# Transposed inverse of each level by TensorE transposes, copied back with the next level's first product

### Which function is being tuned?

```python
kk = jnp.einsum('bnthk,bnshk->bnhts', k, k)
m = jnp.where(strict, beta_h[..., :, None] * kk * lmask, 0.0)
eye = jnp.eye(cl, dtype=f32)
t_inv = lax.linalg.triangular_solve(eye + m, jnp.broadcast_to(eye, m.shape),
                                    left_side=True, lower=True, unit_diagonal=True)
u = jnp.einsum('bnhts,bnshv->bnthv', t_inv, v * beta[..., None])
w = jnp.einsum('bnhts,bnshk->bnthk', t_inv, k * (beta * jnp.exp(gam))[..., None])
```

### Which lines change?

From level 2 on, DT is made anew as the transpose of DU: two TensorE transposes per stream stand ahead of the level's first products, in the same PSUM bank, and one ScalarE copy takes both to SBUF (DT and DY are neighbours now, so it writes 128x2x256 instead of 128x256). The second product for DT and VectorE's subtraction from DT are gone. At level 0 the product with the identity matrix becomes a transpose. The first products lie at column 256 of their bank.

```diff
-        DSET = [[wscr[:, at + 512 * i:at + 512 * (i + 1)] for i in range(9)] for at in (...)]
+        DSET = [[wscr[:, at + 512 * i:at + 512 * (i + 1)] for i in (0, 1, 2, 3, 4, 5, 7, 6, 8)] for at in (...)]
+        DTY = [v3(wscr[:, at + 512 * 5:at + 512 * 7], 2) for at in (PARTS * HALF - 9 * 512, 0)]
...
+                                for h in (2 * hs, 2 * hs + 1) if v > 1 else ():
+                                    o = (h % 2) * nt
+                                    pe.transpose(IBANK[i][hs][0:nt, o:o + nt], DU[0:nt, h * nt:(h + 1) * nt], ident[0:nt, 0:nt])
                                 for h in (2 * hs, 2 * hs + 1):
                                     c = slice(h * nt, (h + 1) * nt)
-                                    ins = mm(IBANK[i][hs][0:nt, (h % 2) * nt:(h % 2 + 1) * nt], DMB[0:nt, c],
-                                             DU[0:nt, c] if v else ident[0:nt, 0:nt])
+                                    o = 256 + (h % 2) * nt
+                                    if v:
+                                        ins = mm(IBANK[i][hs][0:nt, o:o + nt], DMB[0:nt, c], DU[0:nt, c])
+                                    else:
+                                        ins = pe.transpose(IBANK[i][hs][0:nt, o:o + nt], DMB[0:nt, c], ident[0:nt, 0:nt])
                                 ins.then_inc(S("dy_mm"), 1)
...
-                                for h in (2 * hs, 2 * hs + 1) if v < len(levels_of(i)) - 1 else ():
-                                    c = slice(h * nt, (h + 1) * nt)
-                                    o = (h % 2) * nt
-                                    ins = mm(bank[0:nt, 256 + o:256 + o + nt], DY[0:nt, c], DT[0:nt, c])
...
-                                act(DY[0:nt, 2 * hs * nt:(2 * hs + 2) * nt], IBANK[i][hs][0:nt, 0:2 * nt],
-                                    ACT.Copy).then_inc(S("dy"), 1)
+                                c = slice(2 * hs * nt, (2 * hs + 2) * nt)
+                                if v > 1:
+                                    ins = act(DTY[i % 2][0:nt, :, c], v3(IBANK[i][hs], 2)[0:nt, :, 0:2 * nt], ACT.Copy)
+                                else:
+                                    ins = act(DY[0:nt, c], IBANK[i][hs][0:nt, 256:256 + 2 * nt], ACT.Copy)
+                                ins.then_inc(S("dy"), 1)
...
-                                if v < nlev - 1:
-                                    go(tt(DT[0:nt, c], DT[0:nt, c], b[0:nt, 256:256 + 2 * nt], ALU.subtract))
                                 do(tt(DU[0:nt, c], DU[0:nt, c], b[0:nt, 0:2 * nt], ALU.subtract), "dtu")
```

More of the change, by code:

```diff
@@ L308, in build @@
         DSP = v3(w(512, NH * NK), NH)
-        DSET = [[wscr[:, at + 512 * i:at + 512 * (i + 1)] for i in range(9)] for at in (PARTS * HALF - 9 * 512, 0)]
+        DSET = [[wscr[:, at + 512 * i:at + 512 * (i + 1)] for i in (0, 1, 2, 3, 4, 5, 7, 6, 8)] for at in (PARTS * HALF - 9 * 512, 0)]
+        DTY = [v3(wscr[:, at + 512 * 5:at + 512 * 7], 2) for at in (PARTS * HALF - 9 * 512, 0)]
         DY = DSET[0][7]
@@ L827, in invert @@
                                 after(pe, "dy", l, at_update(i, v, hs))
-                                bank = IBANK[i][hs]
                                 for h in (2 * hs, 2 * hs + 1):
@@ L831, in invert @@
                                     o = (h % 2) * nt
-                                    ins = mm(bank[0:nt, o:o + nt], DT[0:nt, c], DY[0:nt, c])
-                                for h in (2 * hs, 2 * hs + 1) if v < len(levels_of(i)) - 1 else ():
-                                    c = slice(h * nt, (h + 1) * nt)
-                                    o = (h % 2) * nt
-                                    ins = mm(bank[0:nt, 256 + o:256 + o + nt], DY[0:nt, c], DT[0:nt, c])
+                                    ins = mm(IBANK[i][hs][0:nt, o:o + nt], DT[0:nt, c], DY[0:nt, c])
                                 ins.then_inc(S("dtu_mm"), 1)
@@ L1908, in invert @@
                                     do(tt(v3(DU[0:nt, c], 2), mid(ident[0:nt, 0:nt], 2),
-                                          v3(b[0:nt, 0:2 * nt], 2), ALU.subtract), "dtu")
+                                          v3(b[0:nt, 256:256 + 2 * nt], 2), ALU.subtract), "dtu")
                                     continue
                                 after(ve, "dtu_mm", l, at_update(i, v, hs))
-                                if v < nlev - 1:
-                                    go(tt(DT[0:nt, c], DT[0:nt, c], b[0:nt, 256:256 + 2 * nt], ALU.subtract))
                                 do(tt(DU[0:nt, c], DU[0:nt, c], b[0:nt, 0:2 * nt], ALU.subtract), "dtu")
```

### Where does the old version spend its time?

One profiled execution on the slowest core, in us unless ns is written; L12 is line 12 of the kernel. 1 busy time (PEld: TensorE's weight loads), 2 busy tenths in 40 slices (PEclk: granted clock), 3 DMA queues, 4 the chain that ended last, 5 costly groups with the idle time before them and its releaser, 6 DMA issues.

```text
span 2054.2 us, 25480 instructions
## 1 busy us (share of the span) xinstructions
PE 1913.9 (93%) x10376; PEld 1575.9 (77%) x10376; DVE 1466.7 (71%) x1831; ACT 1092.8 (53%) x1105; POOL 12.6 (1%) x27
## 2 busy tenths in 40 slices
PE   6997889899999989896999999999999999999995
PEld 3994757899989957565778788787787877878783
DVE  3847746654448668466688888888887888878885
ACT  3744223333337542233667676666766766767672
POOL 0000000000000000000000000000000000000000
PEclk9998999999999989797899999999999999999998
DMA  9444264343352442552699899898898998989980
GB/s 383 145 147 183 87 251 159 138 155 112 127 195 103 147 158 102 222 204 83 255 338 360 321 342 349 322 361 322 342 352 322 357 334 333 350 319 358 335 340 27
DMA packets 70616, 505.30 MB, mean 246 GB/s; under 512 B 8064, under 2 KB 8224, under 8 KB 11872
## 3 DMA queue, kind: packets, MB, share of 16 engines
q1 hardware_dynamic: 68112, 488.29, 63.4%
q0 software_dynamic: 2384, 15.34, 2.0%
HBM read 494.88 MB, written 8.72 MB: 245 GB/s over the span
## 4 chain that ended last, share of the span: by engine, by line
issue 55%; PE 31%; DVE 10%; ACT 2%; DMA 1%; SPq 0%; POOL 0%; DVEq 0%; ACTq 0%; POOLq 0%
PE bank L594 30%; DVE wlo L418 1%; DVE work L1687 1%; ACT L1227 1%; DMA raw<-in_ada 1%; ACT work L1227 1%; DVE work L1688 1%; DMA raw<-in_w_in 0%; DVE wscr L1839 0%; ACT wscr L1227 0%; DVE hT L1601 0%; DVE work L1782 0%; DVE wscr L1908 0%; DVE rt L1577 0%; DVE rs L1579 0%
## 5 line engine op out<-in xcount | busy, mean ns | idle before, releaser
L418 DVE TENSOR_TENSOR wlo<-raw,whi 128x2048 fp32r<-128x2048 f32 (+1 forms) x412 | 920.0, 2262 | 212.0 <-ACT whi L413 210.3
L413 ACT ACTIVATE whi<-raw 128x2048 fp32r<-128x2048 f32 (+1 forms) x412 | 761.6, 1889 | 87.4 <-PE bank L594 74.9
L594 PE MATMUL bank<-whi,hg_high 128*128 128x512 f32 x896 | 369.2, 412 | 1.5 <-DVE hg_low L2104 1.5
L594 PE MATMUL bank<-whi,hg_low 128*128 128x512 f32 x896 | 355.2, 396 | 0.0
L594 PE MATMUL bank<-wlo,hg_high 128*128 128x512 f32 x896 | 355.1, 396 | 0.0
L594 PE MATMUL bank<-hh,whi 128*128 128x320 f32 x944 | 299.7, 317 | 23.0 <-DVE hl L1609 18.6
L594 PE MATMUL bank<-hh,wlo 128*128 128x320 f32 x944 | 294.3, 312 | 0.0
L594 PE MATMUL bank<-hl,whi 128*128 128x320 f32 x944 | 294.2, 312 | 0.0
L1227 ACT ACTIVATE work<-bank 128x512 f32<-128x512 f32 (+2 forms) x209 | 97.3, 487 | 274.2 <-PE bank L594 250.6
L594 PEld LDWEIGHTS bank<-hh,whi 128*128 128x128 f32 x944 | 180.7, 191 | 30.6 <-issue 23.7
L594 PEld LDWEIGHTS bank<-whi,hg_high 128*128 128x128 f32 x896 | 169.1, 189 | 43.2 <-issue 4.4
(11 more groups left out here) (243 smaller groups left out, 1895.9 us busy)
## 6 DMA issues: line engine op xcount, KB each, us to landing
raw<-in_moe SPq DMA_DIRECT2D x336, 1024.0 KB, 4.8
raw<-in_ada SPq DMA_DIRECT2D x56, 1024.0 KB, 7.0
raw<-in_w_in SPq DMA_DIRECT2D x30, 1024.0 KB, 4.9
raw<-in_gu SPq DMA_DIRECT2D x22, 1024.0 KB, 4.9
raw<-in_down SPq DMA_DIRECT2D x16, 704.0 KB, 4.0
raw<-in_w_out SPq DMA_DIRECT2D x8, 1024.0 KB, 7.9
work<-in_s_gdn POOLq DMA_DIRECT2D x2, 2048.0 KB, 9.5
out_gdn_s<-work POOLq DMA_DIRECT2D x2, 2048.0 KB, 7.4
```

What stands on the lines that cost most here:

```text
L413: ac.activation(whi[:, part(n), 0:width(n)], raw[:, n % SLOTS, 0:width(n)], ACT.Copy).then_inc(S("w_high"), 1)
L418: ve.tensor_tensor(wlo[:, n % SLOTS, 0:width(n)], raw[:, n % SLOTS, 0:width(n)], whi[:, part(n), 0:width(n)], ALU.subtract).then_inc(S("w_ ...
L594: return pe.matmul(out, lhsT, rhs, start=start, stop=stop, **k)
```

### How fast was the old version?

| | before |
|---|---|
| time, median of 3 runs (lowest to highest) | 2054.32 us (2052.96 to 2056.16) |
| the profiled execution: its own time / its span | 2056.35 us / 2054.2 us |
| mean granted TensorE clock | 0.956 of full |
| PE busy | 1913.9 us (93%), 10376 instructions |
| DVE busy | 1466.7 us (71%), 1831 instructions |
| ACT busy | 1092.8 us (53%), 1105 instructions |

### Did it help?

| | before | after |
|---|---|---|
| time, median of 5 runs (lowest to highest) | 2054.36 us (2052.96 to 2056.66) | 2045.93 us (2043.92 to 2046.2) |
| the profiled execution: its own time / its span | 2056.35 / 2054.2 us | 2045.0 / 2043.1 us |
| mean granted TensorE clock | 0.956 | 0.953 |

The account below looks back on a forecast made before the run. TensorE was taken to bound levels 1 to 4 of tiles 0 and 1; 5.1, 1.6 and 1 us made 7.7 us per layer, 15.4 us for both, less a little for moved waits: 2040 us, range 2034 to 2047 us.

Parts of the forecast that it names:

- A product is two instructions, a transpose one; TensorE loses 5.1 us per layer: Levels 1 to 6, tiles 0 and 1: fewer products, more transposes, at 0.23 and 0.105 us each, save 5.1 us per layer.
- VectorE's missing subtractions end its waits, 1.6 us: Levels 5 and 6: 20 fewer VectorE subtractions per layer, some 0.35 us net each, should end its waits, about 1.6 us.
- Level 0 and tile 2 give about 1 us more per layer: Where the chain through the engines counts, half the update's products go against two more transposes and a longer copy: 1 us.
- The gain reaches the end: After the inverses: no mixer waits for weights and the experts' stream starts earlier by the same amount, 15.4 us for both layers.
- The doubled copy hides: Tiles 0 and 1: ScalarE's doubled copy stays below TensorE's 0.7 us per stream, so it hides.

### Why the prediction came out on the right side and too high in its gain

The forecast was 2040 us with a range of 2034 to 2047 us; the kernel takes 2045.93 us against 2054.36 us before. The direction and the main mechanism held; the gain was 8.4 us and not 14, and the time lies near the upper edge of a range that was wide beside the gain. In what follows, a step such as 3-4 is the time from VectorE's first subtraction from DU at level 3 to the first at level 4.

**The main cause of the gain.** In the inverses of tiles 0 and 1, TensorE and VectorE are both near their limits, TensorE from level 1 to 3 and VectorE from level 3 to 5, and the change relieves both: at levels 2 to 5 TensorE has a net eight instructions fewer per level and VectorE four subtractions fewer. From the first subtraction of level 0 to the last of level 6 the inverse took 42.66 us before in both layers, and 37.26 and 36.87 us after. A level lost 0.96 us where TensorE limits it (7.59 to 6.63 us) and 1.33 us where VectorE does or did (8.28 to 6.95 us and 6.96 to 5.63 us). With TensorE's load put back (a two-instruction product with the identity matrix for each transpose) the kernel took 2052.08 us, 3.4 us under the 2055.49 us of the kernel before in the same job. With VectorE's load put back (a dummy subtraction that nobody reads, as large as the one removed) it took 2055.23 us, nothing under it. Neither relief carries the gain alone: with TensorE's load back the two inverses were 1.3 and 1.6 us shorter than before, with VectorE's 1.4 and 1.6 us, and in the second case the time of the whole kernel showed none of it.

**"A product is two instructions, a transpose one; TensorE loses 5.1 us per layer": held where TensorE limits.** From level 1 to 3 each level takes 0.96 us less, and the term was 8 products for 8 transposes, 1.0 us. It is worth the whole 5.1 us only because VectorE is relieved too: with the dummy subtraction in VectorE the same relief shortened the inverses by 1.4 and 1.6 us.

**"VectorE's missing subtractions end its waits, 1.6 us": about the right size, in other levels.** The two terms together were 6.7 us per layer. With level 0 put back to products, so that no half clock falls into the inverse, it took 36.47 and 36.49 us, 6.2 us less than before in each layer; the two terms were 0.5 us too large in sum. VectorE's part shows at 3-4 and 4-5, where each step lost 1.33 us, four times the 0.33 us that a subtraction adds, and not at the last level, where the prediction looked for it. There TensorE's waits (two of 0.56 us) were only what had piled up: from level 3 on VectorE fell behind, 8.28 us at 4-5 against a TensorE that took 6.5 to 6.7 us per level without a wait, so that TensorE bounded levels 1 to 3 and not, as the prediction had it, 1 to 4. VectorE has other work to do in these levels (the spread, the decay and the addition for the sample tokens, 3.2 us behind level 4). Level 4-5 is still VectorE's after the change: with TensorE's load put back it stays at 6.95 us.

**"Level 0 and tile 2 give about 1 us more per layer": the step that failed.** Tile 2 took 5.96 us before and 5.95 us after: its first subtraction of level 2 came 5.22 us behind that of level 0 and not 5.34 us, as level 1 is shorter without the second product and level 2 nearly as much longer with two more transposes and a wider copy in a chain of only two streams; the last one came at the same time. Nearly all of it ran at 1.2 GHz, in both kernels and both layers. Level 0 is paced by VectorE, so its shorter TensorE work only became idle time: the wait ahead of level 1 grew from 0.70 to 1.66 us. After it the granted clock fell to 1.2 GHz for 3.4 us within level 1, in both layers, which did not happen at that place in the kernel before. With level 0's products put back alone this stretch was gone in both layers, and the step from level 0 to 1 took 4.56 us instead of 5.32 and 4.94 us. With tile 2 put back alone the stretch was still there. So this is shown: the transposes of level 0 cost up to 0.8 us per layer through the clock and gain nothing. Over both layers that is 1.2 us lost, where level 0 and tile 2 were forecast to give 2 us. TensorE's timeline of level 0 (L828, the transposes) and the start of level 1, in the kernel after:

```profile
197.05 1.06 PE L828 MATMUL bank<-cf,wscr 128*128 128x128 f32 x8 [1.09 <-DVE work L1885]
199.78 0.68 PE L595 MATMUL bank<-wscr 128*128 128x128 f32 x4 [1.66 <-DVE wscr L1914]
200.69 5.07 PE L595 MATMUL bank<-wscr 128*128 128x128 f32 x28 [0.23 <-DVE wscr L1914]
```

and in the kernel with level 0 and tile 2 as before (the first row is level 0's products):

```profile
196.60 2.02 PE L595 MATMUL bank<-cf,wscr 128*128 128x128 f32 x16 [1.09 <-DVE work L1889]
199.32 0.68 PE L595 MATMUL bank<-wscr 128*128 128x128 f32 x4 [0.70 <-DVE wscr L1918]
200.24 0.68 PE L595 MATMUL bank<-wscr 128*128 128x128 f32 x4 [0.23 <-DVE wscr L1918]
```

VectorE's pace is the same, 0.92 us per stream in the second; only the filling of the wait ahead of it differs, and, but for one case, the clock of what follows. The case is layer 1 of the kernel with VectorE's dummy subtraction, level 0 and the 6 us behind it (the columns are the stretch, its length, busy us and instructions of PE, PEld, DVE, ACT and POOL, the granted clock, DMA share and GB/s):

```profile
772.00:776.00 4.00, 2.02 (x16) 0.90 (x14) 3.83 (x9) 1.09 (x2) 0.00 (x0) 1.00 0.63 220
776.00:782.00 6.00, 4.54 (x35) 4.09 (x35) 5.48 (x16) 1.53 (x4) 0.00 (x0) 1.00 1.02 433
```

Level 0 has the same transposes and the same 2.02 us of work, and the clock stays full. Of the ten inverses of tiles 0 and 1 on record with transposes at level 0, two per kernel, nine have the 3.4 us stretch; of the six with products none has. Here 0-1 takes 4.89 us, 0.33 us more than the 4.56 us with products, which is the dummy subtraction; so without the stretch the transposes cost nothing, and the loss is the clock's. The Trainium skill, "TensorE: Matmul & The Clock Gate", Part 4 (PE-mode transpose), says that transposes do not count as busy for the clock in the way that matmuls do. The stretch behind level 0 agrees with that in nine of ten cases, but as TensorE was also busy for less time there (2.02 against 2.91 of 4 us), no run here tells the two apart, and neither makes the clock fall each time; at levels 2 to 6, where transposes stand between products, the clock stayed full.

**"The gain reaches the end": held in layer 1, in part in layer 0.** Matched instruction by instruction, the kernel after is 1.0 us ahead at the start of layer 0's inverse, which no part of the change explains, and 6.4 us ahead at its end. It is 5.3 us ahead 20 us later, as the half-clock stretch that both kernels have in the products behind the inverse lasts 6.8 us after and 3.4 us before, and about 4.6 us ahead past tile 2, where it is 17.1 and 10.2 us. It enters layer 1's inverse 5.5 us ahead and leaves it 11.3 us ahead, and 11.1 us stay to the end. The gain of 8.4 us between the medians is smaller: the lead also moved by up to 1.5 us within stretches that the change does not touch, and 25 runs of the kernel before beside a later kernel went from 2049.68 to 2057.75 us, the two fastest of them at the highest granted clock (0.962).

**"The doubled copy hides": held.** With both loads put back and only the copy wide, the kernel took 2056.25 us, ratio 1.0009 (0.9997 to 1.002). A copy takes 0.65 us and a stream of TensorE 0.67 us, so it hides by a hair.

**What stays open.** With level 0 and the whole of tile 2 as before and the rest of the change kept, the kernel took 2040.77 us, 5.2 us less than the change itself. Level 0 alone gave 1.9 us (2044.08 us), tile 2 alone 0.6 us (2045.32 us), neither clear of the scatter, so whether the two add up is not known. The time at half clock in the profiled executions is clearer: 190.4 us in the kernel after, 173.2 us with level 0 alone as before, 190.3 us with tile 2 alone and 169.9 us with both. The mean clock of all runs says the same: 0.953 to 0.957, 0.956 to 0.958, 0.953 to 0.954 and 0.958 to 0.959. So level 0's products bring back most of the half-clock time, more than the two 3.4 us stretches of level 1 itself. Why the stretches further on change with them, and why this is worth 5.2 us with tile 2 and hardly 2 us without, was not found.

### What carries over to other kernels?

Where two engines share a pipelined loop, work out for each level which one limits it, its other duties included, and count there only the relief of that one; then put each load back alone, as one relief may be worth nothing without the other. Work taken off TensorE at a place that another engine paces saves nothing there and is not free: the wait grows, and the granted clock of the next stretch can fall. A change that takes work off an engine and lengthens the chain of each stream pays where there are enough streams to fill the engine (here tiles 0 and 1 from level 2 on); the two streams of tile 2 gained nothing by it.

### What did the runs show of the hardware?

- A float32 128x128 product is two instructions of 0.117 us each, a transpose through TensorE one instruction of about the same time: six instructions of a stream take 0.67 us. The Trainium skill, "TensorE: Matmul & The Clock Gate", Part 4 (PE-mode transpose), tells of some 275 ns for a bfloat16 transpose in a kernel; here, in float32, the record of one lasts 273 ns (median of 88), which agrees, but a pair takes 0.38 us, and between products the pace of 0.11 us is what counts.
- ScalarE's copy from PSUM took 0.43 us per stream for 128x256 in a row of four before (1.72 us) and 0.65 us for 128x512 after (2.59 us): twice the width for 1.5 times the time.
- The clock at level 1 mostly went with what TensorE did at level 0. Where transposes kept it busy for 2.02 of 4 us, 3.4 us at 1.2 GHz followed in nine inverses of ten; in the tenth, with the same 2.02 of 4 us, the clock stayed full. Where products kept it busy for 2.91 of 4 us, the clock stayed full in all six.
- Runs of one kernel differ with the granted clock: of 25 runs of the kernel before, the two at 0.962 took 2049.68 and 2050.56 us, the others, at 0.955 to 0.959, 2053.93 to 2057.75 us.
